# The first MLP product of a decoder step as seven products of halves instead of eight

**Profiler page.** How to read it: one execution, slowest core, us unless ns; L and a number is a source line. 1 busy time by engine, 2 the same in 40 slices (tenths; PEclk the granted TensorE clock), 3 DMA queues, 4 the chain that set the end, 5 groups by cost and what they waited for, 6 DMA issues and landing times.

```text
span 814.0 us, 17256 instructions
## 1 busy us (share of the span) xinstructions
PE 772.5 (95%) x6315; PEld 654.1 (80%) x6315; DVE 513.2 (63%) x984; ACT 450.3 (55%) x902; POOL 100.9 (12%) x113
## 2 busy tenths in 40 slices
PE   5997999999999998999999999999999999999994
PEld 4862577745776653469999999999999999999993
DVE  4638999999574436864878785444447755544444
ACT  4546555511386565766568787443347777633440
POOL 0797353300000001000000000000000100000000
PEclk9998999999999999999999999999999999999997
DMA  8454429999829999643135555555555655555451
GB/s 314 153 167 151 145 105 336 390 394 382 289 65 360 308 339 387 226 163 133 46 115 178 170 170 176 182 169 171 177 173 185 213 180 170 172 176 181 162 174 55
DMA packets 69792, 166.90 MB, mean 205 GB/s; under 512 B 8995, under 2 KB 14628, under 8 KB 69348
## 3 DMA queue, kind: packets, MB, share of 16 engines
q1 hardware_dynamic: 64484, 145.54, 52.6%
q10 hardware_dynamic: 2592, 10.59, 3.7%
q0 software_dynamic: 2656, 9.98, 3.3%
HBM read 161.40 MB, written 4.67 MB: 204 GB/s over the span
## 4 chain that ended last, share of the span: by engine, by line
PE 84%; DVE 5%; ACT 4%; DMA 3%; issue 3%; SPq 1%; DVEq 0%; ACTq 0%
PE bank L1950 48%; PE bank L1517 9%; PE bank L1757 5%; PE bank L1931 5%; PE bank L1627 3%; PE bank L1733 3%; PE bank L1662 3%; DMA regX<-in_cv 1%; DMA regQ<-in_ck 1%; PE bank L1855 1%; PE bank L1867 1%; DVE scp L1100 1%; PE bank L1600 1%; PE bank L1641 1%; PE bank L1880 1%
## 5 line engine op out<-in xcount | busy, mean ns | idle before, releaser
L1367 DVE TENSOR_TENSOR w_lo<-w_raw,w_hi 128x1024 fp32r<-128x1024 f32 x128 | 156.8, 1225 | 120.4 <-ACT w_hi L927 119.8
L927 ACT CAST w_hi<-w_raw 128x1024 fp32r<-128x1024 f32 x128 | 134.1, 1048 | 88.6 <-DMA w_raw<-in_w_mlp 88.6
L1950 PE MATMUL bank<-hn_hi,w_hi 128*128 128x272 f32 x512 | 148.0, 289 | 0.9 <-ACT regQ L909 0.9
L1950 PE MATMUL bank<-h_lo,w_hi 128*128 128x272 f32 x512 | 148.5, 290 | 0.0
L1950 PE MATMUL bank<-hn_hi,w_lo 128*128 128x272 f32 x512 | 148.1, 289 | 0.0
L1950 PE MATMUL bank<-h_hi,w_hi 128*128 128x272 f32 x512 | 147.7, 289 | 0.0
L1950 PE MATMUL bank<-h_hi,w_lo 128*128 128x272 f32 x512 | 147.6, 288 | 0.0
L1950 PE MATMUL bank<-hn_lo,w_hi 128*128 128x272 f32 x512 | 147.1, 287 | 0.0
L1950 PEld LDWEIGHTS bank<-hn_hi,w_hi 128*128 128x128 f32 x512 | 96.3, 188 | 1.2 <-ACT regQ L909 1.1
L1950 PEld LDWEIGHTS bank<-hn_lo,w_hi 128*128 128x128 f32 x512 | 96.4, 188 | 0.1
L1950 PEld LDWEIGHTS bank<-h_hi,w_hi 128*128 128x128 f32 x512 | 96.5, 188 | 0.0
(11 more groups left out here) (288 smaller groups left out, 1386.3 us busy)
## 6 DMA issues: line engine op xcount, KB each, us to landing
w_raw<-in_w_mlp SPq DMA_DIRECT2D x128, 512.0 KB, 3.4
arena<-in_ck SPq DMA_DIRECT2D x96, 256.0 KB, 5.3
arena<-in_cv SPq DMA_DIRECT2D x96, 256.0 KB, 4.4
regQ<-in_ck SPq DMA_DIRECT2D x32, 256.0 KB
regX<-in_cv SPq DMA_DIRECT2D x32, 256.0 KB, 4.1
wring<-in_w_in ACTq DMA_DIRECT2D x12, 512.0 KB, 5.9
wring<-in_w_in SPq DMA_DIRECT2D x8, 512.0 KB, 8.4
regX<-in_xT SPq DMA_DIRECT2D x4, 544.0 KB, 5.7
```

Source lines behind the costliest of these rows:

```text
L927: nc.scalar.copy(w_hi[n % 4][:, :], w_raw[n % 4][:, :]).then_inc(w_hi_rd, 1)
L1367: vec.tensor_tensor(w_lo[n % 4][:, :], w_raw[n % 4][:, :], w_hi[n % 4][:, :].bitcast(F32), ALU.subtract).then_inc(w_lo_rd, 1)
L1950: ins = pe.matmul(out, lhs[s][:, k * P:(k + 1) * P], rhs(k), start=(first and k == 0 and i == 0), stop=(last and k == KT - 1 and i == 2))
```

**Starting point.**

| what | value |
|---|---|
| median time of 3 runs | 815.57 us (812.84 to 817.37) |
| span of the profiled execution (its own time, first to last instruction) | 814.0 us |
| TensorE busy | 772.5 us (95%) |
| VectorE busy | 513.2 us (63%) |
| ScalarE busy | 450.3 us (55%) |
| GpSimd busy | 100.9 us (12%) |
| matmul line of the MLP (L1950) in the chain that ended last | 48% of the span |
| bytes moved | 166.90 MB, mean 205 GB/s |

**Reference program.**

```python
def _layer(x, ...):                       # 544 tokens x 1024
    ...
    x = x + _rmsnorm(mix, g_post_mix)
    f = jnp.square(jax.nn.relu(_rmsnorm(x, g_pre_ffn) @ w_ff1)) @ w_ff2     # 1024 -> 4096 -> 1024
    x = x + _rmsnorm(f, g_post_ffn)
```

**Patch.** The hidden product is cut in two along the hidden channels (A1 rows: channels 0 to 2047, A2 rows: 2048 to 4095), along the 1024 input channels, and along the tokens (the two halves), and is computed by seven products of such blocks (Winograd's form) for all tokens at once. With A the weights and B the normalized input: S1 = A21 + A22, S2 = S1 - A11, S3 = A11 - A21, S4 = A12 - S2; T1 = B12 - B11, T2 = B22 - T1, T3 = B22 - B12, T4 = T2 - B21; M1 = A11 B11, M2 = A12 B21, M3 = S4 B22, M4 = A22 T4, M5 = S1 T1, M6 = S2 T2, M7 = S3 T3. (The kernel keeps S3 and the pairs T3 and T4 with opposite signs.) Each product of 16 tiles has 4 blocks of 128 x 128 in three passes. M1 and M2 of 16 tiles come first, in whole pieces as before; then 16 rounds of M6, M5, M7, M4 and M3 for one tile each, whose half pieces of 128 x 512 have two slots each of rounded parts. S1 and S3 are formed by a load and a second, accumulating transfer of A21 from GpSimd's queue (S3 after ScalarE has negated its base); S2 and S4 are formed on VectorE. VectorE adds the products into the four quarters of the hidden values (six additions in each round); relu and square are written back whole, and the rounded parts of most are made later. The second product (output tiles) keeps its passes, first half and then second half, directly one after the other. The rounded hidden values lie where the rounded inputs were, and those of the second half replace those of the first.

```diff
+            for n in range(4, HT):                       # SyncE's queue
+                eng.wait_ge(prod_mm, done("M2", n - 4))
+                piece(n % 4, n)
...
+            for j in range(HT):
+                eng.wait_ge(prod_mm, done("M6", j))
+                if j + 2 < HT:
+                    load("S2", j + 2)
+                    load("S4", j + 2)
+                if j + 3 < HT:
+                    eng.wait_ge(w_sum_rd, summed("S2", j + 1))
+                    eng.wait_ge(prod_mm, done("M5", j))
+                    load("S1", j + 3)
+                    eng.wait_ge(prod_mm, done("M7", j))
+                    load("S3", j + 3)
+                if j + 2 < HT:
+                    eng.wait_ge(prod_mm, done("M4", j))
+                    load("A22", j + 2)
...
+            def sum1(n):                                 # GpSimd's queue
+                eng.wait_ge(s1_base[n % 2], 16 * (n // 2 + 1))
+                eng.dma_start(b_raw["S1"][place("S1", n)][:, :], a_block("A21", n), accum_op=ALU.add).then_inc(s1_in[n % 2], 16)
+            def sum3(n):
+                eng.wait_ge(neg_rd, n + 1)
+                eng.dma_start(b_raw["S3"][place("S3", n)][:, :], a_block("A21", n), accum_op=ALU.add).then_inc(s3_in[n % 2], 16)
...
+            for j in range(HT):                          # ScalarE, the 16 rounds
+                n = j + 1
+                round_block("A22", j)
+                if j >= 1:
+                    late_hidden("C21", j - 1)
+                if n < HT:
+                    round_block("S2", n)
+                if j + 2 < HT:
+                    negate(j + 2)
+                if j >= 1:
+                    late_hidden("C22", j - 1)
+                if n < HT:
+                    round_block("S1", n)
+                if j >= 1:
+                    late_hidden("C12", j - 1)
+                if n < HT:
+                    round_block("S3", n)
+                    round_block("S4", n)
...
+                eng.wait_ge(h_rd, j + 1)
+                round_hidden(0, j)
...
+            for j in range(HT):                          # VectorE, beside M1 and M2
+                if j >= 1:
+                    add("C11", j - 1)
...
+                if 7 <= j < 11:
+                    normalized_input(1, j - 7)
+                    normalized_input(1, KH + j - 7)
+                    values(j - 7)
+                if j == 11:
+                    rest_of_values("T2")
+                if j == 12:
+                    s2(0)
+                    s4(0)
+                    rest_of_values("T1")
...
+                if j + AHEAD < HT:
+                    rest_of_piece(j + AHEAD)
+            add("C11", HT - 1)
+            for j in range(HT):                          # VectorE, the 16 rounds
+                n = j + 1
+                if j >= 1:
+                    add("C21", j - 1)
+                    add("C22", j - 1)
+                if n < HT:
+                    s2(n)
+                if j >= 1:
+                    add("C12", j - 1)
+                else:
+                    rest_of_values("B22")
+                if n < HT:
+                    s4(n)
+                rest_of_block("A22", j)
+                if n < HT:
+                    rest_of_block("S2", n)
+                    rest_of_block("S1", n)
+                    rest_of_block("S3", n)
+                add("U1", j)
+                if n < HT:
+                    rest_of_block("S4", n)
+                add("U2", j)
+                add("T", j)
...
+                rest_of_hidden(0, j)
...
+                    if half == 0 and i >= FT - 4:        # ScalarE, at the end of the first half's outputs
+                        p = i - FT + 4
+                        eng.wait_ge(piece_mm, n + 1)
+                        for k in range(p * KT, (p + 1) * KT):
+                            round_hidden(1, k)
...
-            for j in range(16):                          # TensorE
-                if j == 0:
-                    hidden_tile(0, 0, 0, False, lambda k: eng.wait_ge(hn_lo_rd, k + 1))
...
-                    hidden_tile(0, j, j % 4, j >= 4)
+            for j in range(HT):
+                first_product(0, j)
...
+                first_product(1, j)
...
+            for j in range(HT):
+                late_product("M6", j)
+                late_product("M5", j)
+                late_product("M7", j)
+                late_product("M4", j)
+                late_product("M3", j)
```

More of the change, by code:

```diff
@@ L68, with done, added, late_bank @@
 PIECE = KT * P
-PIECES = 2 * FT
-ROUND = FT + KT
 AHEAD = 3
+HT = FT // 2
+KH = KT // 2
+BLOCK = PIECE // 2
+LATE = ("S2", "S1", "S3", "S4", "A22")
+SUMS = ("S2", "S4")
+VALUES = ("T2", "T1", "T3", "T4", "B22")
+SECOND = ("M6", "M5", "M7", "M4", "M3")
+def done(name, j):
+    if name in ("M1", "M2"):
+        return 2 * j + (1 if name == "M1" else 2)
+    return 2 * HT + 5 * j + SECOND.index(name) + 1
+def added(name, j):
+    return j + 1 if name == "C11" else HT + 6 * j + ("U1", "U2", "T", "C21", "C22", "C12").index(name) + 1
+def late_bank(name, j):
+    return (6 + 5 * j + SECOND.index(name)) % 8
+def split_block(name, n):
+    return HT + 5 * n + LATE.index(name) + 1
+def summed(name, n):
+    return 2 * n + SUMS.index(name) + 1
+def split_value(name):
+    return KT + KH * VALUES.index(name) + KH
+HIDDEN = 4 * HT
+SPLIT = 6 * HT
 SCP_AT = {1: 0, 2: 256, 3: 640}
@@ L246, in build, with by_tiles, hidden_tile_at, h_hi @@
         rstd = lx[:, 0:NT]
-        normed = lx[:, NT:5 * NT].rearrange("p (s t) -> p s t", s=4)
-        relu_t, square_t = normed[:, 0:2, 0:HALF], normed[:, 2:4, 0:HALF]
+        relu_t = lx[:, 5 * NT:6 * NT].rearrange("p (s t) -> p s t", s=2)
+        def by_tiles(place, n):
+            return place.rearrange("p (k t) -> p k t", t=HALF)[:, 0:n, :]
+        h_all = by_tiles(arena[:, 0:2 * FT * HALF], 2 * FT)
+        h11, h22, h12, h21 = (h_all[:, i * HT:(i + 1) * HT, :] for i in range(4))
+        m1 = h21
+        hn_f32 = [by_tiles(arena[:, 12960 - KT * HALF:12960], KT), h22[:, 0:KT, :]]
+        t2 = h22[:, KT:KT + KH, :]
+        sqO = by_tiles(lx[:, NT:NT + KT * HALF], KT)
+        def hidden_tile_at(half, k):
+            return (k if half == 0 else 2 * HT + k) if k < HT else (3 * HT if half == 0 else HT) + k - HT
+        def h_hi(k):
+            part, c = (hn_hi, hn_lo)[k // KT % 2], half_cols[k // HT]
+            return part[:, k % KT, c]
         half_cols = [slice(hf * HALF, (hf + 1) * HALF) for hf in range(2)]
@@ L368, in build @@
         mlp_ev = sem("mlp_ev")
-        h_sq = sem("h_sq")
+        prod_mm = sem("prod_mm")
+        m1_rd = sem("m1_rd")
+        neg_rd = sem("neg_rd")
+        c_rd = sem("c_rd")
+        h_rd = sem("h_rd")
+        t_rd = sem("t_rd")
+        w_sum_rd = sem("w_sum_rd")
+        a11_in = [sem(f"a11_in{i}") for i in range(2)]
+        late_in = [sem(f"late_in{i}") for i in range(2)]
+        s1_base = [sem(f"s1_base{i}") for i in range(2)]
+        s3_base = [sem(f"s3_base{i}") for i in range(2)]
+        s1_in = [sem(f"s1_in{i}") for i in range(2)]
+        s3_in = [sem(f"s3_in{i}") for i in range(2)]
         h_hi_rd = sem("h_hi_rd")
@@ L462, in _ @@
             piece(3, 3)
[L463 to L470, removed]
+            for n in range(4, HT):
+                eng.wait_ge(prod_mm, done("M2", n - 4))
+                piece(n % 4, n)
+                if n == 7:
+                    load("S1", 0)
+                    load("S3", 0)
+                    load("S2", 0)
+                if n == 8:
+                    load("S4", 0)
+                    load("A22", 0)
+                if n == 9:
+                    load("S1", 1)
+                    load("S3", 1)
+            eng.wait_ge(prod_mm, done("M2", 12))
+            load("S2", 1)
+            load("S4", 1)
+            eng.wait_ge(prod_mm, done("M2", 14))
+            load("A22", 1)
+            eng.wait_ge(w_sum_rd, summed("S2", 0))
+            load("S1", 2)
+            load("S3", 2)
+            for j in range(HT):
[12 more added lines that the diff above has]
+                    load("A22", j + 2)
+            piece(0, FT)
+            piece(1, FT + 1)
+            eng.wait_ge(prod_mm, done("M4", HT - 1))
+            piece(2, FT + 2)
+            eng.wait_ge(prod_mm, done("M3", HT - 1))
+            piece(3, FT + 3)
+            for i in range(4, 2 * FT):
+                eng.wait_ge(piece_mm, i - 3)
+                piece(i % 4, FT + i % FT)
             for k in range(KT):
@@ L963, in _, with keep_m1 @@
             round_piece(2)
[L965 to L975, removed]
+            def keep_m1(j):
+                eng.wait_ge(prod_mm, done("M1", j))
+                nc.scalar.copy(m1[:, j, :], bank[2 * (j % 3)][:, 0:HALF]).then_inc(m1_rd, 1)
@@ new lines, in hidden, with late_hidden @@
+            def hidden(r, name, j):
+                h = {"C11": h11, "C21": h21, "C22": h22, "C12": h12}[name][:, j, :]
+                eng.wait_ge(c_rd, added(name, j))
```

(187 more changed lines are left out.)

199 lines of the change are left out of this document (131 added, 68 removed).

**Estimate beforehand.** TensorE was taken to bound the MLP, busy 388.26 of 388.28 us. The sum was 815.6 - 24.3 + 7 + 7 + 4, given as about 809.5 us; 810 us was predicted, 8 in 10 between 798 and 830.

**After the run.** Change in run time: +2.1%.

The changed kernel takes 832.67 us (median of 4 runs, 831.85 to 835.51) against 816.12 us before (now the median of 4 runs): a ratio of 1.0212, 95% interval 1.0183 to 1.0242; the quotient of the two medians is 1.0203. It is slower by about 17 us, and the time lies outside the predicted range.

A forecast was written before the change was run, and what follows sets the result against it.

The forecast's parts named there:

- the waiting beside M1 and M2: Beside M1 and M2: TensorE needs 48.5 us, VectorE about 55 us; 7 us of waiting was put there.
- The number of matmuls saved: Hidden product in the MLP: 1,344 matmuls instead of 1,536, 192 fewer at 0.1264 us each, 24.3 us off the path.
- the three terms for waiting in the forecast: Waiting added to the sum: 7 us beside M1 and M2, 7 us in the rounds, 4 us at the turns.
- the transfers should keep up, the sums are started over a round ahead: Rounds: 512 KB land in 3.4 us from SyncE's queue, 8.2 us from GpSimd's, with sums started over a round ahead.
- The size of a round: 16 rounds: 8.0 us each, against TensorE 7.6, VectorE 7.9 and ScalarE about 6.5 us; 7 us lost in all.
- The named way to a slower result: Rounds: nearly full VectorE and ScalarE queues or late accumulating transfers; 9.2 us a round, about 829 us; slower by over 0.5%: 0.30.
- The turns: Turns into the outputs and between their halves, where rounded values are remade: another 3 to 4 us.

**Why the prediction was wrong.**

About 810 us were forecast, 798 to 830, and 832.67 us were measured. (The terms of the forecast's sum give 809.3 us, where it says 809.5.) The main cause is the order in which one queue issued two kinds of transfers; the second is that the waiting beside M1 and M2 was put too low.

**The number of matmuls saved was right, their price only in part.** Seven products take 1,344 matmuls instead of 1,536, forecast as 24.3 us off the path at 0.1264 us each; the profiles count 6,123 matmuls for 6,315, 192 fewer. But the price is that of the full granted clock. In the MLP TensorE's busy time fell only from 388.3 to 377.0 us, 11.3 us, since the matmuls that were left took 13.0 us longer; the mean granted clock was 0.96 beside M1 and M2 and 0.95 in the 16 rounds. Idle time of TensorE grew by 32.9 us. Together these 45.9 us are what the three terms for waiting in the forecast, 18 us, should have covered.

**The step that failed first: "the transfers should keep up, the sums are started over a round ahead".** This is the main cause of the slower time. The forecast looked at how long a transfer takes to land, 3.4 and 8.2 us, and not at what the queue that issues it waits for. The transfers themselves were quick enough: S3's landed in a median of 6.5 us. But GpSimd issues them in one order, the sum S1 of the next tile ahead of the sum S3 of this one, and stood 102.8 of the 144.6 us of the rounds waiting for S1's base to land. In all rounds but the last a ready S3, its base negated, lay behind that wait for 3.1 to 9.1 us: one negated by 525.53 us had its transfer issued at 534.65. The late S3 held ScalarE's cast (19.0 us of waits in the rounds), that the splits on VectorE, and they TensorE. With nothing changed but that S3's transfer is issued ahead of the next S1's, the 16 rounds fell from 144.6 to 127.6 us in the profile and the kernel from 832.67 to 821.62 us, into the forecast's range. With all sums by transfer left out the rounds took 124.5 us, close to the 121.3 us that TensorE needs at the full clock.

The Trainium skill, in "PSUM — Partial Sum Buffer", section "Engine vs sequencer instructions", says that "ScalarE/VectorE/GpSimdE queues are strict FIFO"; the trace agrees, with S3's issue 0.5 us behind S1's in all rounds but the last, and 0.3 us behind its negation once the order was changed. In "DMA: Bandwidth & Descriptors", section "SWDGE vs HWDGE vs iDMA", it says that a transfer which accumulates can only be issued from GpSimd; no run here shows that, but all 32 of this kernel do go through that one queue, so that the order of its list decides which goes first.

**The size of a round was wrong, 9.0 us for 8.0, and the reason given for 8.0 was too.** It was put down to VectorE with 7.9 us of work. VectorE was busy 108.5 us in the rounds, 6.8 us a round, since operations that wait for nothing overlap: four subtractions of 272 columns one behind the other took 1.49 us, where one alone has 0.43. After the swap of the two transfers a round took 127.6 / 16 = 8.0 us: the forecast's figure, but with VectorE busy for only 85% of it and TensorE for 97%, so that the figure is met by luck. The named way to a slower result, nearly full queues or late transfers with 9.2 us a round and 829 us in all, is what happened, by its second half; it was given as the exception and was the case. That its 829 us lie near the measured time is in part luck: it took 9.2 us for a round that measured 9.0, and left the waiting beside M1 and M2 at 7 us.

**The waiting beside M1 and M2 was mis-sized: 7 us forecast, 18.1 measured.** VectorE's work was well estimated, about 55 us and 53.2 measured. What was left out is that 53 us of work in an in-order list, most of it behind the casts of another in-order list, did not pack into 53 us, and that TensorE ran slower behind its own stands. Of the 18.1 us TensorE stood 4.8 before M6 for an addition behind other splits, 4.0 for the sum of squares of the second half and 5.0 for the splits of whole pieces; its matmuls took the other 4.4 us, at a clock of 0.96. Leaving out 16 of VectorE's operations freed 6 us of its time and shortened the stretch by 1.8 us. Putting ScalarE's cast of the next piece ahead of relu and square broke a ring of addition, relu, square, cast and subtraction that took 3.49 us a tile where TensorE needs 3.03, and gave 3.3 us in the profile. In time it gave 1.8 us by the medians, within the noise, and 5.0 us when S3's transfer was first too. The rest is read from the trace and was not tried: neither the 4.8 us nor the 4.0 us was removed by a run, so what this stretch would cost without them stays open.

**The turns were nearly right:** 3 to 4 us forecast, 4.5 us measured in the stretch of the output tiles. The chain that ended last of the changed kernel at the turn from the first half's outputs to the second's shows eight subtractions and a piece's split, 3.96 us, for each 3.03 us of TensorE:

```profile
715.57 1.23 DVE w_lo L1773
716.79 2.82 DVE h_rest L1769 x8
719.61 1.14 DVE w_lo L1773
```

**In sum, by the profiles:** 24.3 us saved at the full clock; 23.3 us lost in the rounds, 17.0 of them by the order of two transfers; 18.1 us lost beside M1 and M2; 4.5 us at the outputs. With S3's transfer ahead of S1's and ScalarE's cast ahead of relu the kernel took 816.59 us, a ratio of 1.0007 (0.9975 to 1.0039) to the kernel before: the seven products then cost as much as they save.

**What to carry to other kernels.**

Where a queue issues two kinds of transfers that wait for different things, order its list by when each becomes ready, not by tile: here ready transfers behind others whose base was still loading cost 17 us of the rounds in the profile, and 11 us of the timed medians. A saving on the engine that is always busy is only worth what the other engines can deliver in the shorter time, and for that count the rings (add, activate, cast, subtract, add again) beside the busy time: one took 3.49 us a tile where TensorE needed 3.03, and breaking it gave 3.3 us of the stretch. When leaving work out of the engine that seems full returns a third of its time, the amount of work was not all that held it.

**What the runs showed of the hardware that was not expected.**

An accumulating transfer costs the DMA engines more per byte than a plain one. In the changed kernel GpSimd's queue moved 8.39 MB more than before (18.37 against 9.98 MB) and took 9.8% instead of 3.3% of the 16 engines' span, 0.77% per MB; the plain loads of SyncE's queue took 50.2% for 141.35 MB, 0.36% per MB. DMA queues of the kernel after (packets, MB, share of 16 engines):

```profile
q1 hardware_dynamic: 69092, 141.35, 50.2%
q0 software_dynamic: 7264, 18.37, 9.8%
```

The packets of the plain loads took no longer beside the sums: 50.2% of a span of 833.7 us with them and 51.4% of 812.2 us with the 32 sums left out, for the same bytes, 419 and 417 us. But with the sums left out the plain half pieces landed in a median of 3.1 us instead of 4.4, and the DMA share of the rounds was 0.48 instead of 0.73.

TensorE's granted clock fell in the rounds to a mean of 0.95, parts of them at 1.2 GHz, where the MLP of the kernel before had 1.00 in its long stretches; with the swap of the two transfers it was 0.98, and without any sums 0.99. For the same 960 matmuls TensorE was busy 129.7 us in the changed kernel and 124.3 us with the swap: its waits cost more than their own length. In the changed kernel TensorE stood 4.8 us and then ran from 477.80 to 480.00 us at a granted clock of 0.50, which is 1.2 GHz; after 507.00 to 510.00, with 0.28 us of work, it ran from 510.00 to 516.00 at 0.50 again; from 519.00 to 525.00, busy throughout, it had 1.00, which is 2.4 GHz. A slower clock need not lengthen a stretch: without any sums the matmuls beside M1 and M2 took 2.2 us longer (55.08 for 52.89 us, clock 0.92 for 0.96), and the stretch was as long as before (66.60 for 66.66).
